# Sample's matrix memory laid out by sample, head and quarter of value rows; modulation blocks multiplied around the sample's gate

## What was changed

The sample's memory is loaded by (sample, head, quarter of the value rows): a partition holds 32 value rows of one head of one sample, 16 of them in each of two tiles. The key and the query of a partition are then one row, made once by eight small matmuls with a spreading constant; the gated value by 16 matmuls, and the decay is one number per partition, so that decay and update are one operation. VectorE makes four operations in each of eight rounds. The result goes back to rows of samples by 16 matmuls. `kq_rows` and its waits are gone, and the zeroing of its operand with them. The modulation blocks 4 and 5 go between the logits of the last two samples, 6 between the gate's two transposes, 7 after the gate; 8 to 11 come one place earlier, value pages start in the first tile of the prompt's attention, and pages are spread through the second tile's output projection.

```diff
-        CS = [x.rearrange("p (b h k) -> p b h k", b=4, h=MH) for x in (MOD[:, 0:2048], RA[:, 0:2048])]
+        CS = [MOD[:, 0:2048], RA[:, 0:2048]]
+        LT_BANK = [6, 7, 6, 7, 6, 7, 6, 6]
...
-                if c == 9:
+                if c == 8:
                     q.wait_ge(sems("ada_out"), 12)
                     q.dma_start(mods[:, 2 * DM:], MOD[0:NB + 1, 2 * DM:]).then_inc(sems("mods_out"), 16)
-                elif c == 11:
+                elif c == 9:
...
-                elif c == 12:
+                elif c == 11:
...
-                q.dma_start(CS[e].rearrange("p b h k -> p (b h) k"),
-                            A["state_C"][:, 4 * e:4 * e + 4].rearrange("o b h v k -> v (o b h) k")).then_inc(sems("cs_in"), 16)
+                q.dma_start(CS[e], A["state_C"].rearrange("o b h (x v) k -> (o b h x) (v k)", x=4)[:, 2048 * e:2048 * (e + 1)]
+                            ).then_inc(sems("cs_in"), 16)
...
-            for b in (6, 7):
-                logits_T(b)
-            E.wait("lt_out", 2)
+            logits_T(6)
+            E.wait("lt_out")
+            for i in (4, 5):
+                ada(i)
+            logits_T(7)
+            E.wait("lt_out")
             E.wait("gate_in")
             tr(bank[4][0:NB, 0:P], gs)
             E.op(tr(bank[4][0:NB, P:2 * P], rmx), "gate_mm")
-            for i in (4, 5):
-                ada(i)
+            ada(6)
             E.wait("gate_in")
             E.op(tr(bank[4][:, 256:256 + NB], RA[0:NB, 5000:5128]), "gate_mm")
...
+            ada(7)
             q.wait_ge(sems("rs_seen"), 1)
...
                 if t:
                     values()
+                    ada(9)
+                    values()
+                else:
                     ada(8)
                     values()
-                else:
-                    ada(6)
-                    ada(7)
                 E.wait("probs")
...
                 if t:
-                    ada(9)
+                    ada(10)
...
-            ada(10)
+            ada(11)
...
-                    for k in range(4):
-                        m = mm(bank[6][32:32 + NB, k * P:(k + 1) * P], YS[:, k, :], eye)
                     E.op(m, "kqn_T")
-                    ada(11)
-                values()
+                if c:
+                    values()
...
+            spread = lambda at: cst[0:NB, C_SPR + at:C_SPR + at + P]
+            for e in range(2):
+                for h in range(MH):
+                    mm(bank[5][:, P * (1 + e):P * (2 + e)], spread(SPREAD + 12 - 4 * h), KQN[:, e * N + h * P:e * N + (h + 1) * P],
+                       start=(h == 0), stop=(h == MH - 1))
             E.wait("smem_in")
-            E.op(mm(bank[5][:, 0:32], ones8, KQW), "smem_mm")
+            E.op(mm(bank[5][:, 0:1], KQW, cst[0:NB, C_UPTO + NB - 1:C_UPTO + NB]), "smem_mm")
             E.wait("smem_in")
-            for h in range(MH):
-                m = tr(bank[6][:, h * 8:(h + 1) * 8], EV[:, h * P:(h + 1) * P])
+            for y in range(16):
+                m = mm(bank[6][:, 0:32], spread(15 - y), EV[:, 32 * y:32 * (y + 1)], start=(y == 0), stop=(y == 15))
...
-            for j in range(2):
-                block_in(BO + j)
-                m = y_rows(0, j, smem_and_values(j))
-            E.op(m, "y_mm")
+            block_in(BO)
+            y_rows(0, 0, page_at(4))
+            block_in(BO + 1)
+            E.op(y_rows(0, 1, page_at(0, 4)), "y_mm")
...
-            E.wait("kq_used", 2)
-            y_rows(1, 0, page_at(5))
-            E.op(y_rows(1, 1, page_at(0)), "y_mm")
+            y_rows(1, 0, page_at(0, 3, 6))
+            E.op(y_rows(1, 1, page_at(2, 5)), "y_mm")
             values(4)
             h2_T(0)
             E.wait("smem_ready")
-            for h in range(MH):
-                m = tr(bank[5][0:NB, h * P:(h + 1) * P], numS[:, h * 8:(h + 1) * 8])
+            for y in range(16):
+                m = mm(bank[5][0:NB, 32 * y:32 * (y + 1)], cst[:, C_EYE + y:C_EYE + P:16], numS)
...
+                if t == 0:
+                    ada_out(1)
                 E.wait("probs")
...
-                if t == 0:
-                    ada_out(1)
                 E.wait("attn_mm")
...
-            for b in range(NB):
-                C = CS[b // 4][:, b % 4, :, :]
-                E.wait("kq_rows")
-                E.op(v.tensor_tensor(C, C, wcB[:, 4 * b:4 * b + 4].unsqueeze(2).broadcast_to([P, MH, P]), ALU.mult))
-                step(v.tensor_tensor(T4, four(bank[KQ_BANKS[b % 2][0]][:]), evT[:, b:b + 25:8].unsqueeze(2).broadcast_to([P, MH, P]), ALU.mult))
-                step(v.tensor_tensor(C, C, T4, ALU.add))
-                step(v.tensor_tensor(T4, C, four(bank[KQ_BANKS[b % 2][1]][:]), ALU.mult), "kq_used")
-                step(v.tensor_reduce(numS[:, b:b + 25:8], T4, AX, ALU.add))
+            k_row, q_row = (bank[5][:, P * (1 + e):P * (2 + e)].unsqueeze(1).broadcast_to([P, 4, P]) for e in range(2))
+            T4f = R1[:, 16 * R:16 * R + N]
+            for i in range(8):
+                C = CS[i // 4][:, i % 4 * N:(i % 4 + 1) * N]
+                step(v.tensor_tensor(T4, k_row, evT[:, 4 * i:4 * i + 4].unsqueeze(2).broadcast_to([P, 4, P]), ALU.mult))
+                step(v.scalar_tensor_tensor(C, C, wcB, T4f, ALU.mult, ALU.add))
+                step(v.tensor_tensor(T4, four(C), q_row, ALU.mult))
+                step(v.tensor_reduce(numS[:, 4 * i:4 * i + 4], T4, AX, ALU.add))
```

More of the change, by code:

```diff
@@ L69 @@
 WPITCH = 24 + 32 * PK
+SPREAD = P + 16
 def steps_of(n):
@@ L127, in constants @@
     quarter = np.tile(np.eye(32), (4, 4)) / 4.0
-    cst = np.concatenate([eye, upto, past_t, past_s, head_sum, pick, lower, iota, again, rows_of, own, sel, group, quarter], 1)
+    spread = np.zeros((P, 2 * SPREAD))
+    for b in range(NB):
+        spread[b, 16 * b + 15] = 1.0
+        spread[b, SPREAD + 16 * b + 12:SPREAD + 16 * b + 16] = 1.0
+    cst = np.concatenate([eye, upto, past_t, past_s, head_sum, pick, lower, iota, again, rows_of, own, sel, group, quarter, spread], 1)
     def bucket(d):
@@ L151 @@
 C_QTR = C_GRP + PK
-C_ALL = C_QTR + P
+C_SPR = C_QTR + P
+C_ALL = C_SPR + 2 * SPREAD
 def u_col(s):
@@ L319, in build @@
         st12 = small(12)
-        wcB = small(32)
+        wcB = small(1)
         evT = small(32)
@@ L354, in build @@
         F_BANK = (4, 2, 6)
-        KQ_BANKS = ((5, 6), (1, 3))
         ones8 = cst[0:NB, C_UPTO + NB - 1:C_UPTO + NB].broadcast_to([NB, P])
@@ L367, in build @@
         T4 = R1[:, 16 * R:16 * R + N].rearrange("p (h n) -> p h n", h=MH)
-        KQW = R1[0:NB, 16 * R + N:16 * R + N + 32]
+        KQW = R1[0:NB, 16 * R + N:16 * R + N + P]
         VO = R1[:, 16 * R + 2 * N:16 * R + 4 * N].rearrange("p (e n) -> p e n", e=2)
@@ L528, in _ @@
             E.op(g.memset(half[:], -0.5))
-            E.op(g.memset(W2[:, 3 * P + 64:4 * P], 0.0))
-            E.op(g.memset(W2[:, 5 * P:], 0.0), "pool_zero")
             E.sync()
@@ L749, in logits_T @@
                     E.wait("lt_out")
-                E.op(tr(bank[6 + b % 2][:, 0:P], LK[b % 2]), "lt_T")
+                E.op(tr(bank[LT_BANK[b]][:, 0:P], LK[b % 2]), "lt_T")
             q.sem_inc(sems("lt_T"), 2)
@@ L925, in _ @@
                     for k in range(8):
-                        tr(bank[5 + k // 4][0:NB, (k % 4) * P:(k % 4 + 1) * P], YS[:, (k + 4) % 8, :])
-                    for k in range(4):
-                        m = mm(bank[6][32:32 + NB, k * P:(k + 1) * P], YS[:, k, :], eye)
+                        m = tr(bank[5 + k // 4][0:NB, (k % 4) * P:(k % 4 + 1) * P], YS[:, (k + 4) % 8, :])
                     E.op(m, "kqn_T")
-                    ada(11)
-                values()
+                if c:
+                    values()
                 E.wait("mm_diag")
@@ L971, in mix_T @@
                 E.op(m, "tail_mm")
[L973 to L981, removed]
             for h in range(MH):
@@ L986, in _ @@
             mix_T(0, 0)
-            E.wait("ev_out")
-            E.wait("pool_zero")
-            kq_rows(0)
             E.wait("mixT_out")
@@ L994, in _ @@
             E.wait("mixT_out")
-            kq_rows(1)
             values()
@@ L1005, in y_rows, with page_at @@
                 return m
-            def smem_and_values(j):
+            def page_at(*ks):
                 def between(k):
[L1010 to L1013, removed]
-                return between
-            for j in range(2):
-                block_in(BO + j)
-                m = y_rows(0, j, smem_and_values(j))
-            E.op(m, "y_mm")
+                    if k in ks:
+                        values(1)
+                return between
+            block_in(BO)
+            y_rows(0, 0, page_at(4))
+            block_in(BO + 1)
+            E.op(y_rows(0, 1, page_at(0, 4)), "y_mm")
             def h2_T(t):
@@ L1285, in logits_T @@
                 E.wait("lt_T")
-                E.op(a.activation(LTv[:, b, :], bank[6 + b % 2][:, 0:P], ACT.Copy, scale=SC_A, accum_out=gs[:, b:b + 1]), "lt_out")
```

(27 more changed lines are left out.)

## The computation

```python
# modulation: six vectors per row from the conditioning
sh1, sc1, g1, sh2, sc2, g2 = split((silu(c) @ w_ada + b_ada), 6)       # w_ada 1024 x 6144
h = standardize(x) * (1 + sc1) + sh1
parts = h @ w_in                                                      # q, k, v, memory's q, k, v, gates
# sample: block-sparse attention over 16 pages each of cache_k, cache_v (128 x 512)
gate = einsum(q, kmean); sel = top_k(gate, 3); p = softmax(...); attn = p @ v_sel
# sample: one step of the matrix memory, C is (8 samples, 4 heads, 128 v, 128 k)
C_new = wc * C + ws * v k^T ;  num = C_new @ q ;  n_new = wc * n + ws * k
mixed = concat(attn, mem)
x = layer_norm(ALPHA * x + g1 * (mixed @ w_out))
h2 = standardize(x) * (1 + sc2) + sh2
# experts: per row 8 heads x 16 experts, picked by product keys
f = sum_k  softmax(best)_k * gelu(h2 . expert_u[idx_k]) * expert_v[idx_k]
x = layer_norm(ALPHA * x + g2 * f)
```

## Where the time went without the edit

| what | us |
|---|---|
| median of three runs | 1096.04 |
| profiled execution, its time | 1098.61 |
| profiled execution, its span | 1096.7 |
| TensorE matmul busy | 859.5 |
| VectorE busy | 750.3 |
| GpSimd busy | 634.4 |
| logits of the last sample: TensorE's wait for VectorE (180 to 245 us) | 11.1 |
| chain: a late transfer of value pages begins / lasts | 334.81 / 7.45 |
| chain: VectorE's norm of the second prompt tile begins | 363.16 |
| chain: GpSimd's first gather begins | 388.59 |

### Profiler output for the unedited kernel

The page is one execution under the profiler, slowest core; times in us unless marked ns, Lnnn a source line. Parts: engine busy times, 40 slices in busy tenths (PEclk is TensorE's granted clock), DMA queues, the critical chain, the costliest instruction groups (busy, mean ns, idle before and its releaser), DMA issues.

```text
span 1096.7 us, 10252 instructions
## 1 busy us (share of the span) xinstructions
PE 859.5 (78%) x3071; PEld 319.0 (29%) x3071; DVE 750.3 (68%) x1708; ACT 101.8 (9%) x324; POOL 634.4 (58%) x608
## 2 busy tenths in 40 slices
PE   2799995587799986988887877778767777777776
PEld 0475644144332473322322111111111111111111
DVE  2358789544567898776676777676876677677654
ACT  0111111371010121000001000000100000000000
POOL 0035556941000056777777777777777777777772
PEclk8899996689779987999998999999999999999998
DMA  9979999689999999999999999999999999999995
GB/s 318 387 253 371 386 393 383 253 321 355 321 329 359 311 327 407 409 410 409 409 410 409 409 409 409 409 409 410 409 411 410 409 410 408 405 409 409 405 403 199
DMA packets 142684, 413.21 MB, mean 377 GB/s; under 512 B 14931, under 2 KB 24056, under 8 KB 139532
## 3 DMA queue, kind: packets, MB, share of 16 engines
q0 software_dynamic: 76608, 278.97, 64.2%
q1 hardware_dynamic: 50900, 110.13, 27.8%
q10 hardware_dynamic: 15122, 23.47, 6.1%
HBM read 406.18 MB, written 6.37 MB: 376 GB/s over the span
## 4 chain that ended last, share of the span: by engine, by line
DMA 38%; POOL 20%; PE 15%; DVE 10%; issue 9%; SPq 6%; ACT 2%; ACTq 0%; POOLq 0%; DVEq 0%; PEldq 0%
DMA ring<-in_expert_v,vidx 19%; POOL ring L593 17%; DMA ring<-in_expert_u,idx 9%; PE bank L661 7%; PE bank L664 6%; DMA ring<-in_cache_k 6%; SPq L464 4%; DMA ring<-in_w_ada 3%; DVE ring L1946 2%; SPq L459 2%; DVE ra L1599 1%; POOL ht L559 1%; DMA ring<-in_cache_v 1%; PE bank L672 1%; POOL mod L557 1%
## 5 line engine op out<-in xcount | busy, mean ns | idle before, releaser
L664 PE MATMUL bank<-ring,mix 128*32 128x512 f32 (+1 forms) x1088 | 461.7, 605 | 124.1 <-DMA ring<-in_expert_v,vidx 115.8
L1946 DVE CUSTOM_DVE_ANT_0 ring<-ring,bank 128x1024 f32<-128x1024 f32 x256 | 311.4, 1217 | 161.8 <-DMA ring<-in_expert_u,idx 160.4
L593 POOL DMA_INDIRECT ring<-in_expert_u,idx x264 | 253.4, 960 | 104.4 <-issue 68.6
L593 POOL DMA_INDIRECT ring<-in_expert_v,vidx x256 | 244.7, 956 | 81.2 <-issue 57.9
L664 PEld LDWEIGHTS bank<-ring,mix 128*32 128x32 f32 (+1 forms) x1088 | 89.1, 110 | 461.0 <-DMA ring<-in_expert_v,vidx 283.1
L549 POOL TENSOR_TENSOR ra<-ra 128x1024 f32<-128x1024 f32 x32 | 75.0, 2346 | 88.5 <-DVE ra L1599 88.5
L1599 DVE TENSOR_TENSOR ra<-ring,bank 128x2048 f32<-128x2048 f32 x32 | 73.1, 2287 | 35.4 <-PE bank L661 19.9
L661 PE MATMUL bank<-ht,ring 128*128 128x264 f32 (+2 forms) x512 | 93.2, 344 | 5.2 <-DVE w L1589 2.6
L537 POOL TENSOR_TENSOR small<-small 128x1 f32<-128x1 f32 (+1 forms) x9 | 7.5, 837 | 148.3 <-DVE small L1850 121.8
L661 PEld LDWEIGHTS bank<-ht,ring 128*128 128x128 f32 x512 | 81.5, 199 | 17.4 <-issue 7.6
L661 PE MATMUL bank<-ring,ht 128*128 128x512 f32 (+1 forms) x240 | 81.8, 599 | 1.9 <-ACT ht L1428 0.8
(11 more groups left out here) (334 smaller groups left out, 753.7 us busy)
## 6 DMA issues: line engine op xcount, KB each, us to landing
ring<-in_cache_k SPq DMA_DIRECT2D x128, 256.0 KB, 8.4
ring<-in_cache_v SPq DMA_DIRECT2D x128, 256.0 KB, 5.7
ring<-in_w_ada SPq DMA_DIRECT2D x10, 2048.0 KB, 10.5
ring<-in_w_in ACTq DMA_DIRECT2D x5, 2048.0 KB, 14.8
ring<-in_expert_u,idx POOLq DMA_INDIRECT x264, 13.0
ring<-in_w_in SPq DMA_DIRECT2D x2, 2048.0 KB, 20.5
ring<-in_w_ada ACTq DMA_DIRECT2D x2, 2048.0 KB, 10.7
ring<-in_w_out SPq DMA_DIRECT2D x2, 2048.0 KB, 12.5
```

Of the source, the lines that this page charges most:

```text
L593: nc.gpsimd.indirect_dma_start(ring_t[:, to:to + DM], None, table, bass.IndirectOffsetOnAxis(index[:, at:at + 1], 0)).then_inc(sems(f"{rin ...
L664: return nc.tensor.matmul(out, lhsT, rhs, start=False, stop=False, skip_group_check=True)
L1946: E.op(v.tensor_tensor_reduce(out=u, in0=u, in1=h2, scale=1.0, scalar=0.0, op0=ALU.mult, op1=ALU.add, accum_out=w[:, k:k + 1]), "u_slot_free")
```

## Expected

Expert gathers near 410 GB/s from about 410 us set the end, so their start and earlier idle DMA count. Terms 9 + 2 + 1 - 2 = 10 us faster gave 1086 us, range 1077 to 1093.

## On the chip

Slower: a run takes 0.54% more time than it did.

The change made the kernel slower: 1103.38 us, median of eight runs (1102.55 to 1106.24), against 1097.53 us for the kernel before beside it. The ratio is 1.0054, 95% interval 1.0041 to 1.0067.

What follows compares the result with a forecast made beforehand.

Steps and rivals of the forecast that it cites:

- The sum: The prediction's total over the kernel: 9 + 2 + 1 - 2 = 10 us gained.
- the new order of loads: In the serial stretch, blocks 4 to 7 multiplied in TensorE's waits bring later loads forward: 9 us gained.
- the new memory: In the second part, less TensorE and VectorE work and larger state pieces, less added matmuls: about 1 us gained.
- the size of the small matmuls: In the second part, 24 smaller matmuls on TensorE were put at about 7 us.
- 10.0 us of broadcast rows: In the second part, TensorE's broadcast rows go; with less VectorE work and an earlier output projection, 2 us gained.
- the 16 behind the gated values together with the block at the gate: One block between the gate's transposes and 16 small matmuls after the gated values: 2 us charged.
- 9 us from idle DMA: In the serial stretch, about two 2 MB blocks move into 13 us of idle DMA, 9 us of it taken.
- TensorE's waits for pages from 245 to 300 us: These 8.2 us of waits are returned first by earlier value pages; the rest comes between 312 and 342 us.
- VectorE did lose work: In the memory update, one of five operations dropped in each of eight rounds: 5.5 us, partly off the path.
- The 1 us for state rows in larger pieces: State rows loaded in 8 KB pieces instead of 512 B save perhaps 1 us of DMA.
- The strongest rival named in the prediction: Late block holds gate's transpose and first probabilities, matmuls lengthen memory's chain: about 1100 us; any slowdown given 0.07.

## Afterwards

### Why the prediction was wrong

The forecast was 1086 us, 10 us faster; the kernel became 0.54% slower (1.0041 to 1.0067). By the sum, the new order of loads was to give 9 us and the new memory about 1 us. Each put in alone, the order changed nothing (1097.78 for 1098.21 us) and the memory lost 7.9 us (1106.09 us).

**The main cause.** The new layout of the sample's memory needs 25 small matmuls at the start of its update: eight spread key and query over the partitions, one the decay, 16 the gated value. They stand on TensorE in one burst directly behind the prompt's second chunk, last 10.87 us, and everything behind them starts 9.8 us later than before, the value products that free SyncE's page slots too. With four of the 25 left the burst took 1.8 us, the stretch from the second chunk's end to the first gather fell from 94.0 to 85.2 us, and the kernel went from 1.0054 of before to 0.9979 (1103.38 and 1094.33 us). The new memory without the new order had the whole loss (1.0076 of before), the new order without the new memory none (1.0005).

**The step that turned the gain into a loss: the size of the small matmuls.** The sum put 24 of them at 7 us, 0.29 us each, set that against 10.0 us of broadcast rows taken away, and charged 2 us for the 16 behind the gated values together with the block at the gate. Those 16 took 7.01 us, the eight for key and query 3.78 us, and all 25 took 10.87 us, at a granted clock of 0.50. Where the eight ran at 1.00, with the burst moved, they took 2.0 us, 0.25 us each: the price was near that of the higher clock, and the burst did not get it. Columns hardly mattered: the trace has 219 ns for an entry of 32 columns and 236 ns for one of 128, two entries to a matmul, so in this burst the count of matmuls sets the time. The weight loads fit that: 6.9 us busy within those 7.0 us. The Trainium skill, "TensorE: Matmul & The Clock Gate", section "LDWEIGHTS (loading the stationary operand)", says that a load's time goes by the columns loaded and not by the contraction rows. The trace agrees that few rows buy nothing: a load of 8 rows by 128 columns took 328 ns here, one of 128 by 128 among the transposes right behind 216 ns, both at a clock of 0.50. Why the two differ stays open. In no term of the sum were the 16 matmuls that bring the result back; they took 1.1 us, where four transposes had taken 0.6 us, and lay off the chain in the changed kernel.

**The place.** Busy time taken away and added was treated as equal wherever it lies. The 10.0 us of broadcast rows had lain between output-projection matmuls and value products; the stretch without them wins back only 4.0 of the 9.8 us by the second tile's norm (it begins at 368.98 for 363.16 us). The new burst lies in one piece at the head of the chain, at a granted clock of 0.50, the 1.2 GHz level. Another place did not mend it: with the burst moved behind the transposes and eight value products the kernel was still 0.35% slower than before (0.14 to 0.56%), because the last value pages then arrived at 368.6 us and VectorE waited for them.

**The largest term, which failed as well: 9 us from idle DMA.** The sum took it that blocks multiplied in TensorE's waits would bring the loads behind them forward. Modulation blocks 4 and 5 did go into TensorE's wait, the first block load came 9.8 us earlier, and DMA's share from 200 to 215 us rose from 0.71 to 0.98. But the page behind the last block was issued only 1.9 us earlier with the new order alone (243.61 for 245.52 us), because each load waits for the multiplication of a block or page ahead of it. Idle DMA moved instead of vanishing: in the changed kernel its share was 0.52 from 230 to 245 us (0.73 before). With the new order alone DMA won 3.6 us until 245 us and lost 3.3 us from there to 300 us, and SyncE's wait for page slots between 193 and 300 us grew from 7.7 to 14.1 us. TensorE's waits for pages from 245 to 300 us, which the sum expected back first, did shrink, from 8.2 to 2.8 us, and the second chunk still ended at 301.08 for 300.46 us. The time with the new order alone was 1.0005 of before (0.9986 to 1.0025). Beside that the attention's second tile came 7.5 us later; whether the lead would have lasted without this delay is open, since the run meant to show it delayed the attention as well.

**What was right but gained nothing.** VectorE did lose work (58.62 for 63.07 us in the stretch), and then waited 13.0 us for the broadcast modulation rows and 8.4 us for TensorE at the norms. The 1 us for state rows in larger pieces has some support: the queue that carries the state needed 11282 packets for 15122 at the same 23.47 MB, and 5.9% of the DMA engines' time for 6.1%, about 2 us; what that is worth in the kernel's time was not tried by itself. The kernel with four of the small matmuls, which leaves out most of the spreading, shows what the new memory, the new order and the larger pieces gave together without it: 0.9979 of before, with an interval that includes no change (0.9953 to 1.0006).

The strongest rival named in the prediction, about 1100 us by a late block at the gate and a longer memory chain, was right in both its events and came within 4 us of the time, but only one half cost time: the memory's chain lengthened, and that accounts for the loss. The late block held TensorE for 3.2 us between the gate's transposes, and the first probabilities were copied 9.4 us later (231.04 for 221.67 us); nothing of this shows at the end of the second chunk (300.39 for 300.46 us).

### What to carry to other kernels

Price a rearrangement made by TensorE by the number of matmuls and their weight loads, at the clock of the stretch where it will run, and not by columns alone (here an entry of 32 columns cost 219 ns and one of 128 columns 236 ns): a layout that saves VectorE one operation in five can cost more in spreading its operands. Then ask what starts behind the new burst; here it held back the products that free the page slots, and DMA went idle a stage later. A lead won by an earlier load is kept only if every wait between it and the end gets earlier too, so follow it to the last load that waits for a slot before writing it into the sum.

### What the runs showed of the hardware that was not expected

TensorE's clock stood at 0.50, the 1.2 GHz level, through the whole burst although matmul entries followed one another without a gap for 10.87 us; just before it TensorE had waited 3.8 us. The kernel before stood at 0.50 in the same place (300 to 310 us), so the burst met the lower clock there. With the burst moved, its 128-column part ran at 1.00 and took about 2.0 us for 3.8, and during the 32-column part behind it, 6.49 us of uninterrupted matmuls, the mean granted clock was 0.54 again. So a stretch that the profile shows as fully busy can still lie at the lower level.
